# Head norms by rounded sums: squares split in a high and a low part

### Which function is being tuned?

```python
def rmsnorm(x, gain):
    xf = x.astype(jnp.float32)
    y = xf * lax.rsqrt(jnp.mean(xf * xf, axis=-1, keepdims=True) + EPS)
    return (y * gain.astype(jnp.float32)).astype(x.dtype)

def l2norm(x):
    return x * lax.rsqrt(jnp.sum(x * x, axis=-1, keepdims=True) + EPS)
...
    # gated deltanet, 4 heads of 128
    q = l2norm(q.reshape(b, t, DN_HEADS, DN_HEAD_K).astype(jnp.float32)) * (DN_HEAD_K ** -0.5)
    k = l2norm(k.reshape(b, t, DN_HEADS, DN_HEAD_K).astype(jnp.float32))
    ...
    o = rmsnorm(o, out_gain) * jax.nn.silu(zf)
...
    # differential attention, 4 heads, queries and keys in pairs of 64
    q = rmsnorm(q.reshape(b, t, DF_HEADS, 2, DF_HEAD_QK), q_gain) * (DF_HEAD_QK ** -0.5)
    k = rmsnorm(k.reshape(b, t, DF_HEADS, 2, DF_HEAD_QK), k_gain)
    ...
    o = rmsnorm(o, out_gain).astype(jnp.float32) * (1.0 - lambda_init)
```

### What was edited?

Eight of the 24 sums, the first norms (`hn` 0 to 7), stay as they are. For the other 16, ScalarE writes its square rounded into `square_hi`; GpSimd makes the plain square itself from the same source, then subtracts the rounded one from it and writes the rounded rest into `square_lo`. TensorE adds two rounded products, with rounded copies of the ones that VectorE makes once. In GpSimd's program the two operations stand ahead of the low parts of the weight block that follows the last one ScalarE has split at that point (`squares_beside`).

```diff
+HN_PLAIN = 8
...
+        square_hi = [sb(f"square_hi{i}", [P, T], F32R) for i in range(2)]
+        square_lo = [sb(f"square_lo{i}", [P, T], F32R) for i in range(2)]
+        ones_r = {name: sb(f"{name}_r", [P, P], F32R) for name in ("ones", "ones64")}
...
@@ ScalarE @@
-                    w = src.shape[-1]
-                    nc.scalar.activation(square[q % 2][:, 0:w], src, ACT.Square).then_inc(s_sq, 1)
+                    dst = square if q < KD + HN_PLAIN else square_hi
+                    nc.scalar.activation(dst[q % 2][:, 0:T], src, ACT.Square).then_inc(s_sq, 1)
...
-                nc.scalar.activation(heads(square[q % 2][:, 0:T]), qkv[:, 0:4, n * P:n * P + P], ACT.Square).then_inc(s_sq, 1)
+                nc.scalar.activation(heads(square_hi[q % 2][:]), qkv[:, 0:4, n * P:n * P + P], ACT.Square).then_inc(s_sq, 1)
...
@@ VectorE @@
             few("ab", ("ab",), rs0, xt[0], 16)
+            dve.wait_ge(s_small, 48)
+            for name in ("ones", "ones64"):
+                nc.vector.tensor_copy(ones_r[name][:], K(name)).then_inc(s_onesr, 1)
             key = ("ab_t",)
             wait_result(dve, key)
-            dve.wait_ge(s_small, 48)
...
@@ TensorE @@
-            def sums(key, n, w, ones="ones"):
+            def sums(key, ones="ones"):
 
                 ps = begin(key)
-                for i in range(n):
-                    q = done["sq"]
+                q = done["sq"]
+                if q < HN_PLAIN:
                     pe.wait_ge(s_sq, KD + q + 1)
...
+                    m = mm(ps[:, 0:T], K(ones), square[q % 2][:, 0:T], True, True)
+                else:
+                    pe.wait_ge(s_onesr, 2)
+                    pe.wait_ge(s_sqlo, q - HN_PLAIN + 1)
+                    mm(ps[:, 0:T], ones_r[ones][:], square_hi[q % 2][:], True, False)
+                    m = mm(ps[:, 0:T], ones_r[ones][:], square_lo[q % 2][:], False, True)
+                m.then_inc(s_sqd, 1)
+                done["sq"] += 1
...
@@ GpSimd @@
+            def square_low(src):
+
+                q = squared[0]
+                squared[0] += 1
+                raw = square[q % 2][:, 0:T]
+                pool.wait_ge(s_sqd, q - 1)
+                G.own(nc.gpsimd.tensor_tensor(heads(raw) if len(src.shape) == 3 else raw, src, src, ALU.mult))
+                G.sync()
+                pool.wait_ge(s_sq, KD + q + 1)
+                nc.gpsimd.tensor_tensor(square_lo[q % 2][:], raw, square_hi[q % 2][:].bitcast(F32), ALU.subtract).then_inc(s_sqlo, 1)
+
+            def head_square(i):
+
+                if i < 4:
+                    wait_evac(pool, ("o", i))
+                    square_low(qkv[:, 0:4, i * P:i * P + P])
+                else:
+                    wait_evac(pool, ("PV", i - 4, NQ - 1))
+                    square_low(dqk[:, i - 4, :])
+
+            def squares_beside(b):
+
+                for p in range(FIRST_POINT, LAST_POINT):
+                    last = min(BLOCK[ASIDE_DENSE[0]] + aside_blocks(p + 1) + RING - 1, FFN_FIRST[1] - 1)
+                    if last + 1 != b:
+                        continue
+                    for i in norm_at(p, -1):
+                        wait_evac(pool, ("dqk", i))
+                        square_low(dqk[:, i, :])
+                    for i, first in HO_POINT.items():
+                        if p == first - 1:
+                            head_square(i)
+                if b == BLOCK[("wo", 0)] + RING:
+                    for i in LATE_HEADS:
+                        head_square(i)
...
             for b in range(1, BLOCKS):
+                squares_beside(b)
                 i = ffn_of(b)
                 if i is None:
                     pool.wait_ge(s_hi, whole(b) + 1)
...
-    nc = bacc.Bacc("TRN2", target_bir_lowering=False, num_devices=1)
+    nc = bacc.Bacc("TRN2", target_bir_lowering=False, num_devices=1, dynamic_dma_scratch_size=1024)
```

More of the change, by code:

```diff
@@ L795, in build @@
         s_sqd = sem("square_used")
+        s_sqlo = sem("square_lo_made")
+        s_onesr = sem("rounded_ones_copied")
         s_acc = sem("squares_added")
@@ L2574, in _ @@
                 for i in norms_after(j):
-                    sums(("hn", i), 1, T)
+                    sums(("hn", i))
             def few_t(name, count, src, r=8):
@@ L2631, in aside @@
                 for i in norm_at(p, 1):
-                    sums(("hn", 8 + i), 1, T, "ones64")
+                    sums(("hn", 8 + i), "ones64")
                 for i, first in HO_POINT.items():
                     if p == first + 1:
-                        sums(("ho", i), 1, T)
+                        sums(("ho", i))
                 if p < DF_START or (p - DF_START) % 2:
@@ L2743, in _ @@
                 if j % 2:
-                    sums(("ho", LATE_HEADS[j // 2]), 1, T)
+                    sums(("ho", LATE_HEADS[j // 2]))
             for i in range(1, 5):
@@ L3126, in ffn @@
                         raw_low(i, n + 1, "A22")
+            squared = [HN_PLAIN]
+            def square_low(src):
[28 more added lines that the diff above has]
+                        head_square(i)
             pool.wait_ge(s_halfhi, 1)
```

### Where does the old version spend its time?

How to read it: one execution, slowest core, us unless ns; L and a number is a source line. 1 busy time by engine, 2 the same in 40 slices (tenths; PEclk the granted TensorE clock), 3 DMA queues, 4 the chain that set the end, 5 groups by cost and what they waited for, 6 DMA issues and landing times.

```text
span 1924.2 us, 31665 instructions
## 1 busy us (share of the span) xinstructions
PE 1905.3 (99%) x11974; PEld 1677.7 (87%) x11974; DVE 1182.2 (61%) x2140; ACT 988.1 (51%) x1746; POOL 1016.6 (53%) x1100
## 2 busy tenths in 40 slices
PE   9999999999999999999999999999999999999998
PEld 6788777899999998789998888888888789999996
DVE  7845776877777757985442353334334367777765
ACT  5634454667676656434443252333334357767663
POOL 6432212588487475553333444454444568858554
PEclk9999999999999999999999999999999999999999
DMA  5221111222333333222221312232222222323332
GB/s 198 88 66 45 45 34 34 75 90 89 112 108 102 107 121 107 73 96 67 67 66 52 119 55 94 77 98 83 83 77 77 88 99 80 118 89 121 104 106 88
DMA packets 49653, 168.36 MB, mean 87 GB/s; under 512 B 6368, under 2 KB 8544, under 8 KB 49504
## 3 DMA queue, kind: packets, MB, share of 16 engines
q1 hardware_dynamic: 46576, 160.85, 25.1%
q10 hardware_dynamic: 2928, 5.51, 0.8%
HBM read 164.24 MB, written 2.10 MB: 86 GB/s over the span
## 4 chain that ended last, share of the span: by engine, by line
PE 92%; DVE 6%; ACT 1%; issue 1%; DMA 0%; POOL 0%; DVEq 0%; ACTq 0%
PE slot L2502 90%; DVE qkv L1726 1%; DVE x_lo L2266 0%; PE slot L2971 0%; DVE xt L2258 0%; DVE x_lo L1972 0%; PE slot L2687 0%; DVE qkv L1723 0%; DVE xt L2005 0%; PE slot L2652 0%; DVE slot L1720 0%; DMA small<-small_in 0%; DVE square L2023 0%; DVE h L2000 0%; DVE xt L1679 0%
## 5 line engine op out<-in xcount | busy, mean ns | idle before, releaser
L3049 POOL TENSOR_TENSOR w_lo<-w_raw,w_hi 128x256 fp32r<-128x256 f32 x744 | 600.1, 841 | 717.0 <-ACT w_hi L985 709.5
L2502 PE MATMUL slot<-x_hi,w_hi 128*128 128x264 f32 (+2 forms) x1384 | 469.4, 339 | 1.1 <-DVE x_lo L2266 0.7
L2502 PE MATMUL slot<-x_hi,w_lo 128*128 128x264 f32 (+2 forms) x1384 | 456.8, 330 | 0.0
L2502 PE MATMUL slot<-x_lo,w_hi 128*128 128x264 f32 (+2 forms) x1384 | 455.9, 329 | 0.0
L3055 POOL TENSOR_TENSOR w_lo<-w_raw,w_hi 128x512 fp32r<-128x512 f32 x168 | 218.4, 1311 | 151.8 <-ACT w_hi L1060 149.4
L2502 PEld LDWEIGHTS slot<-x_hi,w_hi 128*128 128x128 f32 x1384 | 260.3, 188 | 34.2 <-issue 7.6
L2502 PEld LDWEIGHTS slot<-x_lo,w_hi 128*128 128x128 f32 x1384 | 260.2, 188 | 25.2
L2502 PEld LDWEIGHTS slot<-x_hi,w_lo 128*128 128x128 f32 x1384 | 260.5, 188 | 24.0 <-issue 1.4
L985 ACT ACTIVATE w_hi<-w_raw 128x1024 fp32r<-128x1024 f32 x189 | 197.3, 1052 | 142.9 <-PE slot L2502 135.5
L2046 DVE TENSOR_TENSOR w_lo<-slot,w_hi 128x512 fp32r<-128x512 f32 x224 | 154.0, 688 | 95.2 <-ACT w_hi L1060 88.8
L2502 PE MATMUL slot<-x_sums_hi,w_hi 128*128 128x264 f32 (+1 forms) x640 | 180.7, 282 | 1.2 <-issue 1.2
(11 more groups left out here) (411 smaller groups left out, 4194.4 us busy)
## 6 DMA issues: line engine op xcount, KB each, us to landing
w_raw<-weights SPq DMA_DIRECT2D x301, 512.0 KB, 3.2
h<-x_t ACTq DMA_DIRECT2D x4, 512.0 KB, 6.7
dec<-decays ACTq DMA_DIRECT2D x4, 264.0 KB, 3.1
const<-consts SPq DMA_DIRECT2D x1, 576.0 KB, 6.6
at_rot<-rotations ACTq DMA_DIRECT2D x1, 528.0 KB, 4.1
ix_rot<-rotations ACTq DMA_DIRECT2D x1, 528.0 KB, 5.7
rt_rot<-rotations ACTq DMA_DIRECT2D x1, 528.0 KB, 3.6
w_raw<-weights SPq DMA_DIRECT2D x2, 256.0 KB, 4.3
```

The source lines that it names most:

```text
L2502: return nc.tensor.matmul(out, lhsT, rhs, start=start, stop=stop, skip_group_check=onto)
L3049: nc.gpsimd.tensor_tensor(w_lo[j][:, piece], w_raw[j][:, piece], w_hi[j][:, piece].bitcast(F32), ALU.subtract).then_inc(s_lo, pieces)
```

### How fast was the old version?

| | us |
|---|---|
| time, median of 3 runs | 1926.51 (1926.51 to 1926.6) |
| span of the profiled execution | 1924.2 |
| TensorE products busy | 1905.3 (99%) |
| VectorE busy | 1182.2 (61%) |
| ScalarE busy | 988.1 (51%) |
| GpSimd busy | 1016.6 (53%) |

### Faster or slower?

New time over old: 1.0096, so slower.

| | us |
|---|---|
| before, median of 4 runs | 1926.51 (1926.49 to 1926.6) |
| changed, median of 4 runs | 1944.45 (1942.24 to 1948.78) |
| ratio | 1.0096, 95% interval 1.0084 to 1.0108 |
| span of the profiled execution, before and changed | 1924.2, 1940.1 |

The change makes the kernel slower, by 17.9 us; 1937 was forecast, with a range up to 1943. The four changed runs differ among themselves with TensorE's mean granted clock: 0.998 at 1942.24 and 1942.69, 0.995 at 1946.22, 0.994 at 1948.78. The profiled execution is the first of them.

What follows compares the result with a forecast made beforehand. The prediction took TensorE to bound the kernel, busy 243.0 of 245 us where the change acts. From 1926.5 us it took off 6.4 for products and added 17 (some 16 of waits, 1 of restarts): 1937 us, range 1930 to 1943.

Steps and rivals of the forecast that it cites:

- The gain of the products: On TensorE, a plain sum costs 0.86 us and two rounded products 0.46; sixteen sums at 0.4 save 6.4 us.
- restarts: On TensorE, starting again after the waits at the sums was to cost 1 us.
- The waits at the sums: At the changed sums TensorE waits for GpSimd's pair, made behind the weight block's low parts: together some 16 us.
- The 3.4 us: The wait of TensorE for GpSimd forecast at the sum at 107.96 us, read from the timeline: 3.4 us.
- The other stages stay: DMA, ScalarE's work and the other stages stay; VectorE's two copies of the ones delay nothing TensorE waits for.
- The strongest way to the other side: GpSimd reaches the squares before the weight block; all waits but about 1 us vanish, near 1921 us; chance of faster 0.07.

### Why the prediction had the direction right and the size wrong

**The main cause of the outcome** is TensorE waiting at eleven of the sixteen sums for GpSimd's low squares: 17.4 us of idle time, 19.2 us of lag, against 5.6 us that the rounded products give back. Leaving GpSimd's work out, with TensorE's products as changed, the kernel took 1921.97 us; with TensorE awaiting write-only work of about the same length it took 1946.14, some 7 of them by a lower clock (about 1939 without that, an estimate); with one GpSimd operation instead of two the waits fell to 5.7 us and the kernel took 1929.62 (this also halves the reading beside VectorE). The prediction named this mechanism, and named the place: GpSimd makes the pair of operations behind the low parts of a weight block that ScalarE has just split. The forecast of 1937 us was 7.4 us short: it sized this term too small, by 3.2 us, and put two losses of TensorE at nothing, 2.4 us away from the sums and 2.0 us of clock. Term by term:

- **The gain of the products, 6.4 us: right in itself, but not kept.** It was read from start to start, as 0.86 us for a plain sum and 0.46 for two rounded ones. With TensorE's new products alone, and GpSimd's work left out, each sum gave back 0.39 us, 6.2 in all, but 1.8 us returned as waits for VectorE and ScalarE, so they were worth 4.5 us of the median. In the changed kernel the sums give back 5.6 us: some 6.5, less 0.9 for the slower first product behind each of the eleven waits, for which the prediction had 1 us under restarts. TensorE being 99% busy didn't mean that the others could deliver earlier.
- **The waits at the sums, 16 us: this step failed by its size.** Set start against start with the kernel before, they are 19.2. The items that the prediction lists (2.3, 3.4, 2.2, 2.3, 2.9, 1 and 1, and 2 for the rest) add up to 17.1 and not to 16, which is 1.1 of the 3.2 us. The four that it read out, at 102, 108, 160 and 338 us of the kernel before, were forecast at 2.3, 3.4, 2.2 and 2.3 us and came out at 2.7, 1.8, 2.9 and 3.0. A pair was priced at 2.6 us, two operations of 1.31; it took 2.4 us with VectorE quiet, up to 3.2 beside VectorE's operations, 2.83 in the mean. The 3.4 us counted the first sum's delay once more: TensorE came to the second sum at 110.3 us instead of 107.96, while GpSimd ended the weight block ahead of it at 109.6 instead of 108.8. That this count was 1.6 us too high hid part of what was too low elsewhere, which is luck.
- **"The other stages stay", no time lost on VectorE: this step failed too.** Away from the sums 2.4 us of lag arise, and VectorE's operations are 15.2 us longer in sum. Most of that seems to run while TensorE waits at a sum anyway: with the waits kept and the reading beside VectorE gone, the kernel would lag by about 3 us less at the same clock, an estimate. With the same reading work beside VectorE and nobody waiting for it, the kernel took 1931.09 us, 9.1 more than without; with work that only writes, 1923.33.
- **The clock: left out.** Two of the changed kernel's four runs show a mean clock of 0.994 to 0.995 and take 3.5 to 6.5 us more than the two at 0.998, which puts the median 2.0 us above them. Where the clock fell in those two isn't shown, since the profiled execution is one at full clock; in the kernel with write-only work awaited, each fall stands in the last 0.7 us of a wait at a sum or within 1.3 us behind it.
- Together: 3.1 us on the waits at the sums and the restarts (20.1 against 17), 2.4 elsewhere and 2.0 of clock, less 0.1 on the products, make the 7.4 us.

**The strongest way to the other side** was that, if GpSimd reached the squares before the weight block, all but 1 us of the waits would vanish and the kernel would take 1921 us. Tried by moving the pair ahead of the block at every point ahead of the late heads (the last two sums), the waits there did vanish, and the kernel took 1937.83 us. The 15 us of waits came back as some 10 us of waits, nearly all for VectorE's results, and the mean clock was 0.994 to 0.997 in each run; in the profiled one it fell twice to half its level behind a wait. The inference from "the wait is gone" to "the time is gained" was wrong. With the pair running while the delta rule's chain needs VectorE, VectorE became the late one.

**Why VectorE is held up.** Operations of 0.68 to 0.69 us with two inputs in SBUF take 1.1 to 1.8 us beside a GpSimd operation that reads two inputs, and GpSimd's own take 1.5 and 1.6 us instead of 1.04 and 1.26. The Trainium skill, page "SBUF — State Buffer", section "Who interferes with whom", says that a VectorE instruction with two SBUF inputs contends with a GpSimd instruction that reads SBUF, not with one that only writes. Its section "Summary: rules for kernel authors" adds that of these two the one that issues second is blocked fully until the first finishes. The traces agree for the large operations: in the changed kernel a GpSimd operation ran from 103.20 to 104.79 us, and a VectorE operation that started at 103.70 ended at 105.34, 0.55 us behind it, where it takes 0.69 alone. With fills in place of the reading work that nobody waits for, the added time on VectorE fell from 16.7 to 4.2 us.

Still open: how much of the 2.4 us of lag elsewhere is VectorE's hold-up (1.8 us of small waits arise without GpSimd's pair too), and at which waits the changed kernel's slower runs lose their clock.

### What carries over to other kernels?

Where the bounding engine is 99% busy, a saving of 0.4 us on a product is lost again as soon as one of its operands comes later than the old one did. Add up, for each use, when the new producer is free in its own program order, then its length beside its neighbours, not alone. Before moving work to GpSimd beside VectorE, ask which VectorE operations with two SBUF inputs stand on the critical chain at that moment, and measure the neighbour alone with nobody waiting for it. A wait that disappears in an experiment is gained only if no second engine was late behind it: look at the new waits before counting the old ones.

### What did the runs show of the hardware beyond what was expected?

- TensorE's clock fell to its half level (1.2 of 2.4 GHz) near the end of a wait or shortly behind it, though the engine was busy for 98% of the span: at five waits of 2.05 to 3.05 us in one execution of the kernel with write-only work awaited, and at two of 2.38 and 1.51 us in one with GpSimd's pair moved ahead. It fell at none in the profiled execution of the changed kernel, whose waits are as long (up to 2.79 us). The four kernels whose waits in this stretch were at most 1.8 us long (GpSimd's pair left out, unawaited, replaced by unawaited fills, or cut to one operation that is awaited) kept 0.998 to 0.999 in all of their 39 runs. The Trainium skill, page "TensorE: Matmul & The Clock Gate", section "What's actually happening", tells of a gate that opens with recent activity and has these two levels alone; the stretches here agree, 0.50 being the lowest and 1.00 the highest of them.
- GpSimd's fills (128x512, 0.53 us) lengthened VectorE's smallest operations: `mx` of 128x2 elements took 0.49 to 0.62 us instead of 0.17. These have one SBUF input.
